# Twelve input products of block 2's mixing layer as seven block products each

**Trace summary.** The page is one execution under the profiler, slowest core; times in us unless marked ns, Lnnn a source line. Parts: engine busy times, 40 slices in busy tenths (PEclk is TensorE's granted clock), DMA queues, the critical chain, the costliest instruction groups (busy, mean ns, idle before and its releaser), DMA issues.

```text
span 3237.5 us, 76009 instructions
## 1 busy us (share of the span) xinstructions
PE 3185.4 (98%) x34760; PEld 2616.3 (81%) x34760; DVE 1049.5 (32%) x2232; ACT 409.6 (13%) x1027; POOL 50.5 (2%) x86
## 2 busy tenths in 40 slices
PE   9999999999999999999998999999999999999999
PEld 6685985777699999999997967588895976688894
DVE  2252564043201101111013661211566562210465
ACT  1240000042111000000001001210100001110100
POOL 0000000000000000000000000000000000000000
PEclk9999999999999999999998999999999999999999
DMA  7423444323699999999996444334444444434442
GB/s 255 151 98 154 182 159 172 144 107 124 240 392 358 360 418 385 426 427 426 427 426 252 172 160 171 130 130 156 157 164 162 181 150 171 155 111 149 157 177 90
DMA packets 63091, 714.11 MB, mean 221 GB/s; under 512 B 7568, under 2 KB 9232, under 8 KB 11888
## 3 DMA queue, kind: packets, MB, share of 16 engines
q1 hardware_dynamic: 59328, 703.62, 55.6%
q0 software_dynamic: 1008, 5.94, 0.5%
q10 hardware_dynamic: 2624, 2.65, 0.4%
HBM read 709.30 MB, written 1.05 MB: 219 GB/s over the span
## 4 chain that ended last, share of the span: by engine, by line
PE 94%; DMA 3%; DVE 1%; ACT 1%; issue 0%; POOL 0%; SPq 0%; POOLq 0%; DVEq 0%; ACTq 0%
PE psum L599 50%; PE psum L790 15%; PE psum L720 10%; PE psum L800 7%; PE psum L855 5%; DMA weight_ring<-in_experts 3%; PE psum L819 1%; PE psum L1152 1%; PE psum L765 1%; PE psum L637 1%; PE psum L633 1%; PE psum L886 1%; PE psum L632 0%; POOL statistics L521 0%; PE psum L1126 0%
## 5 line engine op out<-in xcount | busy, mean ns | idle before, releaser
L599 PE MATMUL psum<-arena,weight_ring 128*128 128x256 f32 (+1 forms) x5408 | 974.3, 339 | 7.6 <-DVE arena L2071 3.8
L599 PEld LDWEIGHTS psum<-arena,weight_ring 128*128 128x128 f32 x5408 | 869.5, 191 | 98.1 <-issue 14.3
L790 PE MATMUL psum<-arena,weight_ring 128*64 128x80 f32 (+2 forms) x14336 | 565.5, 237 | 7.9 <-issue 3.3
L790 PEld LDWEIGHTS psum<-arena,weight_ring 128*64 128x64 f32 x14336 | 542.8, 137 | 17.4 <-issue 9.0
L599 PE MATMUL psum<-weight_ring,arena 128*128 128x128 f32 (+3 forms) x3024 | 511.2, 326 | 2.0 <-DVE arena L1841 2.0
L599 PEld LDWEIGHTS psum<-weight_ring,arena 128*128 128x128 f32 x3024 | 385.9, 192 | 113.9 <-issue 106.8
L800 PE MATMUL psum<-arena,weight_ring 128*64 128x80 f32 (+2 forms) x7168 | 300.1, 237 | 3.0 <-issue 3.0
L1729 DVE TENSOR_TENSOR arena<-arena,psum 128x80 f32<-128x80 f32 (+2 forms) x224 | 54.5, 243 | 716.3 <-ACT arena L1319 716.3
L800 PEld LDWEIGHTS psum<-arena,weight_ring 128*64 128x64 f32 x7168 | 280.4, 137 | 3.6 <-issue 3.6
L855 PE MATMUL psum<-weight_ring,arena 128*128 128x512 f32 x384 | 168.6, 597 | 0.0
L1319 ACT ACTIVATE arena<-psum 128x80 f32<-128x80 f32 (+2 forms) x224 | 54.4, 243 | 744.3 <-PE psum L790 744.3
(11 more groups left out here) (265 smaller groups left out, 1999.4 us busy)
## 6 DMA issues: line engine op xcount, KB each, us to landing
weight_ring<-in_experts SPq DMA_DIRECT2D x224, 1536.0 KB, 12.0
weight_ring<-in_ffn_up SPq DMA_DIRECT2D x44, 2048.0 KB, 7.8
weight_ring<-in_second_wide SPq DMA_DIRECT2D x42, 2048.0 KB, 7.7
weight_ring<-in_first_wide SPq DMA_DIRECT2D x35, 2048.0 KB, 8.8
weight_ring<-in_ffn_down SPq DMA_DIRECT2D x20, 2048.0 KB, 7.7
weight_ring<-in_dense_up SPq DMA_DIRECT2D x11, 2048.0 KB, 7.8
weight_ring<-in_dense_down SPq DMA_DIRECT2D x5, 2048.0 KB, 7.8
weight_ring<-in_ffn_down SPq DMA_DIRECT2D x4, 1024.0 KB, 5.0
```

Of the source, the lines that this page charges most:

```text
L599: m = pe.matmul(o, lhs, rhs, start=i == 0, stop=i == len(terms) - 1)
L790: mm = pe.matmul(psum[g * STRIP:(g + 1) * STRIP, q % 4, m * CAP:m * CAP + tokens], w[:, m, k, g * STRIP:(g + 1) * STRIP], chosen[:, k, 0:t ...
```

**Timings so far.**

- time, median of 3: 3237.35 us (3237.31 to 3238.67)
- span of the profiled execution (its own time is one of the three above): 3237.5 us
- TensorE busy: 3185.4 us (98%), 34,760 matmul instructions
- VectorE busy: 1049.5 us (32%)
- ScalarE busy: 409.6 us (13%)
- layer 2's mixing, 2720 to 2840 us: TensorE / VectorE / ScalarE busy in each 20 us: 20.00 / 0.00 to 7.25 / 1.01 to 6.58 us
- granted TensorE clock in those stretches: 1.00
- TensorE's waits from 1955 to 2170 us (layer 1's mixing): 0.6 us, one wait, for ScalarE

**Reference program.**

```python
def hybrid_layer(x, ...):
    x = x + 0.5 * swiglu(rmsnorm(x, ffn1_norm), ffn1_w_in, ffn1_w_out)
    h = rmsnorm(x, mix_norm)
    p = h @ w_in                       # 256 x 1024 times 1024 x 8448
    a_u, a_v, b_q, b_k, b_v, c_q, c_k, c_v, c_g, gate_pre = jnp.split(p, cuts, axis=-1)
    y_a = gmlp_spatial(jax.nn.gelu(jnp.concatenate([a_u, a_v], axis=-1)), ...) @ w_branch_a
    y_b = swa_attention(b_q, b_k, b_v, attn_sinks) @ w_branch_b
    y_c = retention(c_q, c_k, c_v, c_g, ret_gn) @ w_branch_c
    g_a, g_b, g_c = jnp.split(jax.nn.sigmoid(gate_pre + b_gate), 3, axis=-1)
    x = x + (g_a * y_a + g_b * y_b + g_c * y_c) @ w_out
    x = x + 0.5 * swiglu(rmsnorm(x, ffn2_norm), ffn2_w_in, ffn2_w_out)
    return x
```

**Patch.** Twelve jobs of each layer (a_u, b_q, c_q, c_k, c_v0, c_v1 and six gates) are cut into a 2 x 2 by 2 x 2 block product and made with seven block products in place of eight. VectorE makes four sums of token blocks once per layer, four sums of weight blocks for each job, into spare parts of the ring's slots, and merges the seven results with seven additions. The job becomes two jobs (`name`, with four of the products, and `name_end`, with three), each with its own pair of banks. ScalarE copies the first product to SBUF, and its activations then read the merged result from SBUF. Two buffers of the retention move.

```diff
+SEVENS = order("a_u", "b_q", "c_q", "c_k", "c_v0", "c_v1", "gate_a0", "gate_a1", "gate_b0", "gate_b1", "gate_c0", "gate_c1")
 JOBS2 = order(
...
-    "a_v", "a_u", "b_q", "b_kv", "c_q", "c_k", "a_mix", "c_krow",
-    "c_v0", "c_v1", *attention_order(MAPS2, C_GATES, "c_g"),
+    "a_v", *ended("a_u", "b_q"), "b_kv", *ended("c_q", "c_k"), "a_mix", "c_krow",
+    *ended("c_v0", "c_v1"), *attention_order(MAPS2, C_GATES, "c_g"),
...
 FREED2 = dict(
...
+    **{name: ("merged", 7 * n + 3) for name, n in SEVENS.items()},
+    **{f"{name}_end": ("merged", 7 * n + 7) for name, n in SEVENS.items()},
...
-                        columns(J, name, weights(KT, 512), KT).then_inc(s["full"].sem, 1)
+                def seven_products(name, by_rows=False):
+                    w = weights(KT, 512)
...
+                    for half, terms in ((name, ((of_weights(0, 0), of_tokens(0, 0)), (of_weights(0, 1), of_tokens(1, 0)),
+                                                (of_sums(1), of_token_sums(1)), (of_sums(2), of_token_sums(2)))),
+                                        (f"{name}_end", ((of_sums(0), of_token_sums(0)), (of_sums(3), of_tokens(1, 1)),
+                                                         (of_weights(1, 1), of_token_sums(3))))):
+                        pe.wait_ge(*banks_free(half, l))
+                        for j, (weight, token) in enumerate(terms):
+                            if half == name and j == 2:
+                                pe.wait_ge(*s["mix_weights"].by(l, 4 * SEVENS[name] + 4))
+                            for m in range(1 if by_rows else 2):
+                                at = j * SEQ + m * P
+                                if by_rows:
+                                    mm = product([(pair(J, half)[:, at:at + SEQ], token(k), weight(m, k)) for k in range(KT // 2)])
+                                else:
+                                    mm = product([(pair(J, half)[:, at:at + P], weight(m, k), token(k)) for k in range(KT // 2)])
+                        mm.then_inc(s["full"].sem, 1)
...
                 pe.wait_ge(*banks_free("c_krow", l))
-                pe.wait_ge(*s["ck"].by(l))
+                pe.wait_ge(*merged(l, "c_k"))
...
-                    nc.scalar.copy(place, pair(J, name).rearrange("p (k t) -> p k t", k=4)).then_inc(s[sig].sem, 1)
+                    nc.scalar.copy(mix_terms(name)[:, 3], pair(J, name)[:, 0:SEQ]).then_inc(s["first_copied"].sem, 1)
...
+                def sum_mix_weights(name, unit, by_rows=False):
...
+                    dve.wait_ge(*landed(c, turns))
+                    if n > 1:
+                        dve.wait_ge(*s["full"].by(l, J[f"{list(SEVENS)[n - 2]}_end"] + 1))
+                    v.tensor_tensor(o(0), of(0, 1), of(1, 1), ALU.add).then_inc(s["mix_weights"].sem, 1)
+                    v.tensor_tensor(o(2), of(0, 0), of(0, 1), ALU.subtract).then_inc(s["mix_weights"].sem, 1)
+                    dve.wait_ge(*s["mix_weights"].by(l, 4 * n + 1))
+                    v.tensor_tensor(o(1), o(0), of(0, 0), ALU.subtract).then_inc(s["mix_weights"].sem, 1)
+                    dve.wait_ge(*s["mix_weights"].by(l, 4 * n + 3))
+                    v.tensor_tensor(o(3), of(1, 0), o(1), ALU.subtract).then_inc(s["mix_weights"].sem, 1)
+
+                def merge(name, place, by_rows=False):
...
+                    dve.wait_ge(*s["first_copied"].by(l, n + 1))
+                    v.tensor_tensor(u2, first, start[:, 2], ALU.add).then_inc(s["merged"].sem, 1)
+                    plus(None, first, start[:, 1], 0, 0)
+                    dve.wait_ge(*s["merged"].by(l, 7 * n + 1))
+                    v.tensor_tensor(u3, u2, start[:, 3], ALU.add).then_inc(s["merged"].sem, 1)
+                    dve.wait_ge(*s["full"].by(l, J[f"{name}_end"] + 1))
+                    v.tensor_tensor(u4, u2, end[:, 0], ALU.add).then_inc(s["merged"].sem, 1)
...
+                sum_mix_tokens()
+                sum_mix_weights("a_u", 1)
...
+                sum_mix_weights("b_q", 2)
...
+                merge("a_u", uT)
+                sum_mix_weights("c_q", 4)
+                merge("b_q", bqT)
+                sum_mix_weights("c_k", 5)
...
+                merge("c_q", c_qT)
+                sum_mix_weights("c_v0", 6, True)
...
+                merge("c_k", c_kT)
+                sum_mix_weights("c_v1", 7, True)
...
+                merge("c_v0", cv[:, :, 0:512], True)
+                merge("c_v1", cv[:, :, 512:], True)
                 dve.wait_ge(once["sinks"].sem, l + 1)
...
                 weigh(1)
+                sum_mix_weights("gate_a0", 10)
                 maxima(2)
                 maxima(3)
                 weigh(2)
                 weigh(3)
+                sum_mix_weights("gate_a1", 11)
...
                 for n, branch in enumerate("abc"):
+                    for i in range(2):
+                        merge(f"gate_{branch}{i}", gate_tiles(f"gate_{branch}{i}"))
+                        if branch != "c":
+                            sum_mix_weights(f"gate_{'bc'[n]}{i}", 13 + 3 * n + i)
```

More of the change, by code:

```diff
@@ L129, with ended @@
 C_GATES = spread(0, 0, 1, 0, 1, 0, 0)
+SEVENS = order("a_u", "b_q", "c_q", "c_k", "c_v0", "c_v1", "gate_a0", "gate_a1", "gate_b0", "gate_b1", "gate_c0", "gate_c1")
+def ended(*names):
+    return [part for name in names for part in (name, f"{name}_end")]
 GATES1 = spread(1, 1, 1, 1, 1, 1, 1, 1, 1, 2, 2, 2, 1, 0, 0)
@@ L140 @@
     "ffn1_turn0", "ffn1_turn1", "mix_turn0", "mix_turn1",
-    "a_v", "a_u", "b_q", "b_kv", "c_q", "c_k", "a_mix", "c_krow",
-    "c_v0", "c_v1", *attention_order(MAPS2, C_GATES, "c_g"),
+    "a_v", *ended("a_u", "b_q"), "b_kv", *ended("c_q", "c_k"), "a_mix", "c_krow",
+    *ended("c_v0", "c_v1"), *attention_order(MAPS2, C_GATES, "c_g"),
     "c_scores", "c_state", "c_out0", "c_out1",
-    "gate_a0", "gate_a1", "branch_a0", "branch_a1",
-    "gate_b0", "gate_b1", "branch_b0", "branch_b1",
-    "gate_c0", "c_turn0", "c_turn1", "gate_c1", "branch_c0", "branch_c1",
+    *ended("gate_a0", "gate_a1"), "branch_a0", "branch_a1",
+    *ended("gate_b0", "gate_b1"), "branch_b0", "branch_b1",
+    *ended("gate_c0"), "c_turn0", "c_turn1", *ended("gate_c1"), "branch_c0", "branch_c1",
     "out0", "ffn2_turn0", "out1", "ffn2_turn1")
@@ L163 @@
     ffn1_turn0=("turned_act", 4), ffn1_turn1=("turned_act", 8), mix_turn0=("turned_act", 12), mix_turn1=("turned_act", 16),
-    a_v=("av", 1), a_u=("uT", 1), b_q=("bq", 1), b_kv=("bkv", 3), c_q=("cq", 1), c_k=("ck", 1), c_krow=("ckw", 1),
-    a_mix=("ya_tmp", 4), c_v0=("cv", 1), c_v1=("cv", 2),
+    a_v=("av", 1), b_kv=("bkv", 3), c_krow=("ckw", 1), a_mix=("ya_tmp", 4),
+    **{name: ("merged", 7 * n + 3) for name, n in SEVENS.items()},
+    **{f"{name}_end": ("merged", 7 * n + 7) for name, n in SEVENS.items()},
     **{f"scores{i}": ("biased", 2 * i + 2) for i in range(MAPS2)},
@@ L169 @@
     c_g0=("cg_raw", 1), c_g1=("cg_raw", 2), c_scores=("scT", 4), c_state=("state", 1), c_out0=("o_n", 4), c_out1=("o_n", 8),
-    gate_a0=("gate", 4), gate_a1=("gate", 8), branch_a0=("mT", 1), branch_a1=("mT", 2),
-    gate_b0=("gate", 12), gate_b1=("gate", 16), branch_b0=("m_tmp", 1), branch_b1=("m_tmp", 2),
-    gate_c0=("gate", 20), gate_c1=("gate", 24), c_turn0=("ycT", 4), c_turn1=("ycT", 8),
+    branch_a0=("mT", 1), branch_a1=("mT", 2),
+    branch_b0=("m_tmp", 1), branch_b1=("m_tmp", 2),
+    c_turn0=("ycT", 4), c_turn1=("ycT", 8),
     branch_c0=("m_tmp", 3), branch_c1=("m_tmp", 4), out0=("mix", 1), out1=("mix", 2),
@@ L301, in build @@
         state = view(83, C_HEADS * C_V, "p (h e) -> p h e", h=C_HEADS)
-        ycT = view(16, KT * SEQ, "p (k t) -> p k t", k=KT)
+        yn = view(16, HALVES * D, "p (h d) -> p h d", h=HALVES)
+        ycT = view(51, KT * SEQ, "p (k t) -> p k t", k=KT)
+        mix_tokens = view(8, KT * SEQ, "p (j k t) -> p j k t", j=4, k=KT // 2)
+        early_terms, late_terms = (view(kb, 4 * SEQ, "p (j n) -> p j n", j=4) for kb in (22, 24))
         wsT = view(87, A_GROUPS * P, "p (g t) -> p g t", g=A_GROUPS)
@@ L364, in build @@
                     params=32, sq=6, rs=6, n=6, turned_act=24, turned_dve=24, av=1, av_sq=2, av_rs=1, av_n=2, ws=1, uT=1,
-                    ya_tmp=4, yaT=1, bq=1, bkv=3, bk_moved=32, cq=1, cqw=1, ck=1, ckw=1, cv=2, cg_raw=2, cg=1, scT=4, state=1,
-                    o_stats=8, o_aggr=8, o_rs=2, o_n=8, yc=2, ycT=8, gate=24, m_tmp=4, mT=6, mix=2)
+                    ya_tmp=4, yaT=1, bkv=3, bk_moved=32, cqw=1, ckw=1, cg_raw=2, cg=1, scT=4, state=1,
+                    o_stats=8, o_aggr=8, o_rs=2, o_n=8, yc=2, ycT=8, gate=24, m_tmp=4, mT=6, mix=2,
+                    mix_tokens=4, mix_weights=4 * len(SEVENS), first_copied=len(SEVENS), merged=7 * len(SEVENS))
         moe = Signals(new, "expert_", hidden=EXPERT_UNITS, silu=EXPERT_UNITS, gated=EXPERT_UNITS, taken=4)
@@ L422, in banks, with merged, mix_weights, mix_terms @@
             return psum[:, b:b + 2]
+        def merged(l, name):
+            return s["merged"].by(l, 7 * SEVENS[name] + 7)
```

(132 more changed lines are left out.)

**Outcome.** New time over old: 0.9897, so faster.

| | before | after |
|---|---|---|
| time, median of 4 | 3238.01 us (3237.31 to 3239.04) | 3204.68 us (3203.53 to 3206.50) |
| ratio, 95% interval | | 0.9897 [0.9885, 0.9909] |
| span of the profiled execution | 3237.5 us | 3202.0 us |
| TensorE busy, matmul instructions | 3185.4 us, 34,760 | 3151.1 us, 35,816 |
| VectorE busy | 1049.5 us | 1225.0 us |

The kernel is 33.3 us faster; the forecast was 18.8 us, with 3212 us as the low end of the range.

What follows compares the result with a forecast made beforehand. The mixing stage was taken as bound by TensorE. 3237.35 us less 21.8 (20 x 0.76 + 4 x 1.65) plus 3 for waits gave 3218.5 us, 8 in 10 between 3212 and 3229.

Steps and rivals of the forecast that it cites:

- The bound: Mixing stage: TensorE at full granted clock is the limit, so only its own instruction time and new waits count.
- The c_v term: Two c_v jobs per layer: each goes from 13.80 to 12.15 us on TensorE, 1.65 us less.
- the column term: Ten column jobs per layer: each goes from 13.88 to 13.12 us on TensorE, only 0.76 us less.
- narrow matmuls pay almost as much per column as they save: Column jobs: 112 instructions of 128 columns at 0.117 us replace 64 of 256 at 0.217 us.
- The waits: Mixing stage: merges that a consumer waits for cost about 1 to 2 us per layer, say 3 us in all.
- 7.6 us of sums: Start of the stage: token sums and first weight sums, hidden while TensorE has 6.9 and 3.7 us of work left.
- The forecast's rival: Attention: in-order VectorE leaves sums and merges unhidden, 31 us more, near 3247 us; slower by over 0.2%: 0.06.
- VectorE's part: Per job: four sums at 1.22 us and seven merges at 0.42 us, 7.8 us, hidden beside TensorE's 13.

**Why the direction was right and the size too small.**

**The bound was right.** The forecast held that only TensorE's instruction time and new waits count. From the start of a_v to the start of the output product TensorE was busy without a gap, at full granted clock (1.00), before and after, so the time followed its instruction time alone. That is the main cause: 12 jobs of each of two layers got shorter on TensorE, 32.7 us in the trace of the 33.3 us measured (3238.01 to 3204.68 us).

**The c_v term was right.** The forecast gave 1.65 us for each job that goes from 32 instructions of 512 columns to 56 of 256. Two such jobs went from 27.56 to 24.27 us, 1.645 us each. With these jobs alone put back the kernel took 3211.2 us, 6.6 us more, for four of them.

**The step that failed is the column term.** The forecast priced a 128-column instruction as 0.117 us, the busy time of the network's groups divided by their count, and so a column job at 13.12 us, 0.76 us less than before. It takes 12.51 us: 224 instructions of two jobs in 25.01 us, 0.1117 us each. The network, whose products were already in this form, ran at that pace in the trace of before as well; its starts show it, its busy time does not. TensorE there, start us, duration us:

```profile
1815.61 1.95 PE L599 MATMUL psum<-arena 128*128 128x128 f32 x16
1817.40 1.95 PE L599 MATMUL psum<-weight_ring 128*128 128x128 f32 x16
1819.18 1.95 PE L599 MATMUL psum<-arena,weight_ring 128*128 128x128 f32 x16
```

Sixteen instructions are busy for 1.95 us, but the next sixteen start after 1.79 us. One instruction shows 0.275 us in the profile while its successor starts 0.112 us later, so the last of every stretch reaches about 0.16 us into the next group. The network's instructions change operands, and with them the group, every 16 to 96; the tail is counted each time. The groups of 256 columns from which the forecast priced the old job were 128 and 144 instructions long, and there the same division was right to 1% (0.217 for 0.216 us). So the note under the table of the profile before, by which an instruction takes the group's busy time divided by its count, holds for long groups only, and the bias hit almost only the new price. The Trainium skill, Perfetto Trace Analysis, in the note at the head of the page, calls matmul busy time a bad metric of how close a kernel is to the roofline, because matmuls are pipelined. It says nothing of an instruction's price; for that the trace here shows 0.122 us by busy time for a stretch of 16 and 0.112 us by starts.

The old job was a little cheaper too, 13.81 us by starts for 13.88. So a column job saves 1.31 us and not 0.76, and 20 of them 26.2 us and not 15.2: 11.0 of the 14.5 us by which the forecast fell short. A run of the kernel before, with nothing changed but that the ten column jobs' tokens are moved in two halves of 128, settles that this is the price of the instruction itself, not of the sums or of the new job order: 0.1117 us each, the mixing stages 9.6 us longer in the trace and the kernel 7.5 us slower (0.23%, interval 0.12 to 0.33%), where 0.117 us would have made it 23 us slower. This also corrects the forecast's "narrow matmuls pay almost as much per column as they save": per column 128 wide costs 3.5% more than 256 (0.1117 x 2 against 0.2158), and seven products instead of eight save 12.5%, which leaves 9.4% of the job.

**The waits were overpriced, by 3 us.** The forecast set aside 3 us for merges and sums on which TensorE would wait, a price that it took from no row. TensorE waited no more than before, 0.6 us in each layer. At the start, where the forecast set 7.6 us of sums (its terms make 7.7) against 10.6 us of matmuls, the first job's sums ended at 1973.3 us, 4.3 us before TensorE came to need them, 32 instructions into the job:

```profile
1972.09 1.23 DVE L2183 TENSOR_TENSOR weight_ring<-weight_ring 128x1024 f32<-128x1024 f32 x1
1974.04 28.63 PE L625 MATMUL psum<-arena,weight_ring 128*128 128x128 f32 x240
```

With all weight sums made twice, 117 us more of VectorE's time, the kernel took only 2.9 us longer (3.6 us by the lengths in the trace), and TensorE's new waits were 0.4 and 1.1 us in each layer. The forecast's rival, two sets of sums and two merges per layer unhidden for 31 us, did not occur. The remaining 0.5 us of the shortfall is within the spread of the runs.

VectorE's part was right within a tenth: the forecast gave 1.22 us for a sum and 0.42 us for a merge, and the trace has both, though sums that do not wait for one another start 1.14 us apart (the first job's at 1968.57 and 1969.71 us). VectorE's busy time rose by 175.5 us, where the forecast's 7.8 us for each of 24 jobs and the token sums make 193. The Trainium skill's VectorE: DVE Perf Modes, section on the TRN2 errata, gives (N+151)/0.96 ns for a float32 tensor_tensor; for 1,024 elements an estimate by it is 1.224 us, and the trace's four groups of weight sums have means of 1.219 to 1.225.

**What to carry to other kernels.**

Price a pipelined instruction by the distance of starts over a long stretch, or by the start of the next group, never by busy time over count when groups are short and alternate. Here one engine had no gap and another was idle most of the time, and trading an eighth of the first one's products for additions on the second took 1% off the time, with the sums made ahead and each half of a job in its own pair of banks; whether it pays without these was not tried. Check first what the narrower blocks cost per column. Doubling the suspected cost showed how much margin there was.

**What the runs showed of the hardware.**

Behind a float32 matmul instruction with 128 x 128 stationary values, at full granted clock (1.00), the next starts after 0.1117 us for 128 moving columns (224 in 25.01 us), 0.2158 us for 256 (448 in 96.70) and 0.431 us for 512 (64 in 27.56): nearly in proportion, although each brings its own weight load. An estimate by the Trainium skill, VectorE: DVE Perf Modes, section on the TRN2 errata, which gives 6 + columns cycles at 2.4 GHz for one matmul, taken twice for each of the two instructions of a float32 product (four passes in FP8 and Floating Point Precision, TensorE Precision Notes), is 0.1117, 0.2183 and 0.4317 us: the first agrees, the other two are above what was measured.

VectorE's additions over the same ring of weights did not slow TensorE's instructions: with all weight sums made twice, and VectorE so busy for 179.9 of 230 us, the second pair of column jobs (c_q and c_k) still showed the 25.18 us of busy time that it had after the change alone, with 124.9.

```profile
2005.72 25.18 PE L625 MATMUL psum<-arena,weight_ring 128*128 128x128 f32 x224
```
